# Attention stage: a weight split of GpSimd put behind the last softmax, and two subtractions of VectorE in the other order

### What is the reference?

```python
def reference(x, mem, ...):
    h = x
    h = h + 0.5 * _swiglu(_rms_norm(h, ffn1_norm), w_gate1, w_up1, w_down1)
    ...            # pooling mixer and state-space mixer, added to h
    h = h + _cross_attention(_rms_norm(h, xattn_norm), _rms_norm(mem, mem_norm), w_q, w_kv, w_xo)
    h = h + 0.5 * _swiglu(_rms_norm(h, ffn2_norm), w_gate2, w_up2, w_down2)
    return _rms_norm(h, final_norm)

def _cross_attention(u, mem_n, w_q, w_kv, w_xo):
    q = (u @ w_q).reshape(B_, L, N_XHEADS, XHEAD_DIM)
    kv = mem_n @ w_kv
    ...
    scores = jnp.einsum('blhd,bmhd->bhlm', q, k) / math.sqrt(XHEAD_DIM)
    probs = jax.nn.softmax(scores, axis=-1)
    o = jnp.einsum('bhlm,bmhd->blhd', probs, v).reshape(B_, L, D_MODEL)
    return o @ w_xo
```

### Which lines change?

GpSimd waits, before it splits the third unit of `w_xo`, until all eight sets of probabilities have been normalised (`s_prob` at 8). In step j = 5 VectorE now waits for two products, the result of `attend(5)` and the transpose of step 6, and for the high halves of both; it then writes the low half of the probabilities of step 6, signals TensorE, and only after that writes the low half of the result of step 5. TensorE's and ScalarE's programs stay as they were.

```diff
@@ GpSimd: unit(op)
                 for name, count in op.after:
                     pool.wait_ge(released[name], count)
+                if op.key == late_unit:
+
+                    pool.wait_ge(s_prob, 2 * HEADS)
                 nc.gpsimd.tensor_scalar(hi, src, 1.0, 0.0, ALU.mult, ALU.add).then_inc(s_w_hi, 1)
@@ GpSimd: the stream of units
+            late_unit = stage_units()[1].index(("w_xo", 2))
             stream = iter(plan)
@@ VectorE: the loop over the steps j
                 hd, cols = j // 2, slice(j % 2 * HALF, (j % 2 + 1) * HALF)
-
-                low_half(ua_lo[:, 2 * hd:2 * hd + 2, cols], ua_hi[:, 2 * hd:2 * hd + 2, cols])
+                attended = ua_lo[:, 2 * hd:2 * hd + 2, cols], ua_hi[:, 2 * hd:2 * hd + 2, cols]
                 if j == 2 * HEADS - 3:
-                    turned(j + 1)
+
+                    pairs = []
+                    for _ in range(2):
+                        wait_product()
+                        pairs.append(pair_of())
+                        wait_act()
+                    for pair, (lo, hi) in zip(pairs[::-1], (pt(j + 1)[::-1], attended)):
+                        link(v.tensor_tensor(lo, pair[:], hi.bitcast(F32), ALU.subtract), free)
+                        if pair is pairs[1]:
+                            first(to_pe)
+                else:
+                    low_half(*attended)
```

### What does the profiler show before the change?

The page is one execution under the profiler, slowest core; times in us unless marked ns, Lnnn a source line. Parts: engine busy times, 40 slices in busy tenths (PEclk is TensorE's granted clock), DMA queues, the critical chain, the costliest instruction groups (busy, mean ns, idle before and its releaser), DMA issues.

```text
span 2077.2 us, 24510 instructions
## 1 busy us (share of the span) xinstructions
PE 2033.8 (98%) x9194; PEld 1669.3 (80%) x9194; DVE 1431.3 (69%) x1606; ACT 642.1 (31%) x977; POOL 1198.3 (58%) x799
## 2 busy tenths in 40 slices
PE   8999999999999999999999999999999999999996
PEld 4788888888888887888887888787788888888885
DVE  7778758756877979653243355457886777788688
ACT  5323322233444500001121223325323223244452
POOL 6398889776545533223333331036899998865451
PEclk9999999999999999999999999999999999999998
DMA  6423342447976461422113141311223233278663
GB/s 264 156 99 132 117 140 92 149 135 286 318 235 218 131 185 59 122 74 74 42 50 122 51 163 61 112 41 41 97 97 121 87 120 108 77 283 294 224 209 130
DMA packets 141078, 286.39 MB, mean 138 GB/s; under 512 B 12832, under 2 KB 38048, under 8 KB 140576
## 3 DMA queue, kind: packets, MB, share of 16 engines
q1 hardware_dynamic: 100816, 233.21, 33.2%
q10 hardware_dynamic: 40144, 51.61, 7.6%
HBM read 222.39 MB, written 63.42 MB: 138 GB/s over the span
## 4 chain that ended last, share of the span: by engine, by line
PE 87%; DVE 9%; issue 1%; ACT 1%; DMA 1%; POOL 0%; SPq 0%; DVEq 0%; ACTq 0%
PE ps L529 85%; DVE h L2383 1%; DVE w_lo L2374 1%; PE ps L829 1%; DVE ua_lo L1809 1%; DVE xb_lo L2101 1%; DVE xt_lo L2364 1%; DVE acc L1809 1%; DVE ua_lo L1818 0%; DVE h L2326 0%; DVE x_sq L1809 0%; PE ps L854 0%; DVE h L2146 0%; DMA acc<-in_kv 0%; DVE xb_lo L2112 0%
## 5 line engine op out<-in xcount | busy, mean ns | idle before, releaser
L1150 POOL TENSOR_TENSOR w_lo<-raw,w_hi 128x512 fp32r<-128x512 f32 x352 | 542.4, 1554 | 209.2 <-ACT w_hi L1367 208.0
L529 PE MATMUL ps<-xt_hi,w_hi 128*128 128x512 f32 x1320 | 514.8, 390 | 1.1 <-POOL w_lo L1150 0.7
L529 PE MATMUL ps<-xt_hi,w_lo 128*128 128x512 f32 x1320 | 513.6, 389 | 0.0
L529 PE MATMUL ps<-xt_lo,w_hi 128*128 128x512 f32 x1320 | 513.5, 389 | 0.0
L1367 ACT ACTIVATE w_hi<-raw 128x512 fp32r<-128x512 f32 x462 | 284.9, 625 | 458.7 <-PE ps L529 311.5
L1158 POOL TENSOR_SCALAR w_hi<-raw 128x1024 fp32r<-128x1024 f32 x54 | 62.1, 1149 | 473.5 <-PE ps L529 473.5
L529 PEld LDWEIGHTS ps<-xt_hi,w_hi 128*128 128x128 f32 x1320 | 247.8, 188 | 54.9 <-DVE acc L2176 1.5
L529 PEld LDWEIGHTS ps<-xt_hi,w_lo 128*128 128x128 f32 x1320 | 247.8, 188 | 51.7
L529 PEld LDWEIGHTS ps<-xt_lo,w_hi 128*128 128x128 f32 x1320 | 247.8, 188 | 50.7
L1168 POOL TENSOR_TENSOR raw<-raw 128x512 f32<-128x512 f32 x177 | 266.6, 1516 | 16.2 <-DMA raw<-in_gu 9.1
L529 PE MATMUL ps<-ua_hi,w_hi 128*128 128x512 f32 x608 | 238.6, 392 | 4.7 <-DVE ua_lo L1809 4.6
(11 more groups left out here) (307 smaller groups left out, 2880.9 us busy)
## 6 DMA issues: line engine op xcount, KB each, us to landing
raw<-in_dn SPq DMA_DIRECT2D x264, 256.0 KB, 3.5
raw<-in_gu SPq DMA_DIRECT2D x88, 512.0 KB, 5.0
raw<-in_weights SPq DMA_DIRECT2D x54, 512.0 KB, 3.5
d_act<-f_g SPq DMA_DIRECT2D x20, 512.0 KB, 2.8
d_act<-acc SPq DMA_DIRECT2D x20, 512.0 KB, 2.8
d_act<-sq SPq DMA_DIRECT2D x20, 512.0 KB, 4.2
xt_hi<-d_act SPq DMA_DIRECT2D x20, 512.0 KB, 5.5
xt_lo<-d_act SPq DMA_DIRECT2D x20, 512.0 KB, 4.7
```

Source lines behind the costliest of these rows:

```text
L529: ins = nc.tensor.matmul(out, lhsT, rhs, start=start, stop=stop)
L1150: add(lo, src, hi.bitcast(F32), op=ALU.subtract).then_inc(s_w_low["pool"], 1)
```

### What were the times without the change?

| | before |
|---|---|
| median of three runs | 2075.88 us |
| profiled execution, own time | 2079.0 us |
| its span in the profile | 2077.2 us |
| TensorE busy (PE) | 2033.8 us (98%) |
| VectorE busy (DVE) | 1431.3 us (69%) |
| GpSimd busy (POOL) | 1198.3 us (58%) |
| ScalarE busy (ACT) | 642.1 us (31%) |
| mean granted TensorE clock | 0.993 |

### Did it help?

About level: a run takes 0.17% less time than it did.

The kernel after took 2075.59 us, the median of 20 runs (2070.85 to 2079.01 us). The kernel before, run beside it, took 2078.65 us, also the median of 20 (2074.63 to 2082.12 us), so its three runs shown above, which are among the twenty, had been on its quick side. The ratio is 0.9983, with a 95% interval of 0.9977 to 0.9990: 2.1 to 4.8 us faster. The medians lie 3.06 us apart, which alone would be a ratio of 0.9985.

What follows compares the result with a forecast made beforehand. The attention's second half was taken as bound by VectorE and ScalarE taking turns. Earlier start 2.2 us plus clock 1.7 us made 3.9 us, or 2.2 us if the clock falls; forecast 2072.2 us, range 2070.3 to 2075.0 us.

Steps and rivals of the forecast that it cites:

- The collision: VectorE's subtraction from two SBUF tiles, beside GpSimd's: 1.14 us leaves the chain once the split moves, taken as 1.1 us.
- the feared way to a slower kernel: Moved split slows three VectorE PSUM subtractions by 1.15 us each, clock falls again, time near 2077 us; no separate chance given.
- The order: One VectorE subtraction of 1.22 us leaves the front of the seventh step's signal; about 1.1 us is left after waiting.
- The clock: At attend of step 6, the shorter second wait likely keeps TensorE's clock up, six in ten, giving back 1.7 us.
- Within 0.2%: Whole-kernel time within 0.2% of before: chance 0.63, against 0.33 for faster and 0.04 for slower.

### Why was the prediction right about the change and wrong about the time and the clock?

**Main cause.** The kernel is faster by 3.06 us in the median (ratio 0.9983, interval 0.9977 to 0.9990, which is 2.1 to 4.8 us) because TensorE reaches the eighth and last product with the values (the eighth attend) 3.69 us sooner, counted from the last operation ahead of the edits: 34.00 us became 30.31 us. That is 1.16 us from a collision of GpSimd and VectorE that is gone, 0.97 us from the order of two subtractions of VectorE, and 1.56 us from TensorE's clock, which no longer falls to 1.2 GHz in the seventh attend. All behind it took the same 749.4 and 749.5 us, so nothing was given back. Two more traces of the kernel before put the same stretch at 34.00 and 33.99 us, and one more of the kernel after at 30.30 us.

**The collision, forecast 1.1 us: right.** The prediction said that GpSimd's split slows one subtraction of VectorE, and that moving the split frees it. While GpSimd subtracted for 2.40 us from SBUF, VectorE's subtraction of two SBUF tiles took 2.37 us; with the split moved it takes 1.23 us, and TensorE's wait fell from 1.35 to 0.20 us. With GpSimd's split moved alone the same step took 1.23 us. The Trainium skill, on its page "SBUF — State Buffer", section "Who interferes with whom", says that a VectorE instruction with two SBUF inputs contends with a GpSimd instruction that reads SBUF, and that one with at most one SBUF input, outside its two-port modes, does not. The traces agree on both: three subtractions that read PSUM kept 1.22 to 1.23 us beside the moved split. So the feared way to a slower kernel, those three slowed in their turn, did not come.

**The order, forecast 1.1 us: right, a little large.** The prediction took one subtraction of 1.22 us out of the way of the seventh attend's signal. It brought 0.97 us. VectorE waits 0.29 us for ScalarE's high half, where I had allowed 0.15 us.

**The clock, forecast 1.7 us at six in ten: the size was right and the reason failed.** The twelve matmuls take 2.85 us at a granted clock of 1.00 (2.4 GHz) and took 4.41 us at a mean of 0.61, so 1.56 us; the prediction had counted 2.73 us for them. But it tied the fall to the wait of 1.53 us and took the new order to be what prevents it. With GpSimd's split moved alone that wait stays at 1.53 us and the clock stayed up in three traces of three; in the kernel before it fell in three of three. With the order alone, or with the wait filled by six extra matmuls whose sums are thrown away, it stayed up as well, in one trace each. So either edit brings this term, and it counts once: the split alone saved 2.72 us, the order alone 2.60 us, both 3.69 us. The split's move makes the wait ahead of the third attend shorter and everything after it 1.16 us earlier; why that is enough for a clock that falls some 22 us later was not tried, and stays open.

**The time, forecast 2072.2 us with a range of 2070.3 to 2075.0 us: missed.** The step that failed was the starting point, the level of the kernel before: three runs had a median of 2075.88 us, twenty have 2078.65 us, 2.77 us more, and spread from 2074.63 to 2082.12 us. The forecast took 3.7 us off 2075.88 us, near the 3.9 us of its three terms; the same 3.7 us off 2078.65 us make 2075.0 us, and 2075.59 us was measured. As a ratio, 2072.2 us is 0.9982 of 2075.88 us, and the measured ratio is 0.9983. The range ran from 5.6 to 0.9 us below the starting point, for terms that add up to 3.9 or 2.2 us, and nothing in the prediction speaks of an error of the starting point itself. Within 0.2% was called the likeliest outcome, and it came. That the ratio agrees so closely is in part luck: the interval allows 2.1 to 4.8 us, and the clock's term came by another way than the one forecast.

**Why the spans differ by less than the stretch.** The two profiled executions differ by 2.6 us and not by 3.69 us, as the one of after reached the stage 0.93 us later. It had met a low clock at 800 to 850 us (0.93 against 1.00), where the two programs are the same, and the kernel before had met one at 25 to 40 us (0.89 against 1.00). Such stretches come and go between executions of one kernel: another trace of the kernel before has 1.00 from 25 to 40 us.

### What carries over to other kernels?

When VectorE and GpSimd both work from SBUF, look for a VectorE operation with two SBUF operands that takes twice its usual time, and put GpSimd's work where VectorE reads PSUM; here that cost nothing, as its result was needed later. When one engine owes signals to several others, let it first do what the idle one waits for. Count a clock's fall as one term for the place, not one for each edit that shortens the waits there, and take the level of a kernel that scatters by 7 us from more than three runs: forecast the ratio and widen the range by the scatter.

### What did the runs show that was not expected?

- Who starts first decides who pays when VectorE and GpSimd meet. With GpSimd's subtraction first, VectorE's 1.23 us became 2.37 us and GpSimd's 2.40 us did not change. With VectorE 0.38 us ahead of it, GpSimd's subtraction took 3.22 us instead of 2.41 us, and VectorE 1.37 us instead of 1.22 us. Those 0.15 us too go to an operation of GpSimd that had begun before VectorE's, a copy that ended at 1313.97 us: in both cases VectorE ended 1.07 us after the GpSimd operation that was ahead of it (1297.68 and 1298.75 us, 1313.97 and 1315.04 us). The kernel before has the case of VectorE first elsewhere, where VectorE keeps its 1.23 us and GpSimd takes 3.29 us:

```profile
990.93 1.23 DVE L1809 TENSOR_TENSOR merged<-merged,z_a 128x1024 f32<-128x1024 f32 x1
991.11 3.29 POOL L1160 TENSOR_TENSOR w_lo<-raw,w_hi 128x1024 fp32r<-128x1024 f32 x1
```

  The Trainium skill, page "SBUF — State Buffer", section "SBUF: two separate sides", calls the shared ports "an exclusive lock, not a bandwidth split", which the first to start holds for its whole instruction. The traces agree: the first kept its own time in each of these cases, and the second had to wait.
- The same wait of 1.53 us ahead of the same matmuls goes with a mean granted clock of 0.61 in them in three traces of the kernel before, and of 1.00 in three traces with GpSimd's split moved alone. The fall comes 29.8 to 30.1 us after the last operation ahead of the edits in each of the three, and it is gone, not moved, in the eight traces of the other kernels.
